# Gates of the first 128 prompt tokens written by 128 indirect adding DMAs instead of one-hot matrix products, with the dot products moved later

## The chip, the cores and the metric

The kernel runs on one core of a Trainium2 chip. The metric is the device time of one execution in microseconds (us): three runs of the kernel before took 2962.08 to 2964.57 us, with a median of 2962.67 us.

## The reference

One layer of a decoder is computed for 256 prompt tokens and 64 sample tokens. Its last part is a mixture of single-neuron experts (PEER): each token has 8 heads, each head picks 16 of 128 x 128 experts by two half keys, and the gates are a softmax over the 16 scores:

```python
v1, i1 = lax.top_k(s1, PEER_TOPK)
v2, i2 = lax.top_k(s2, PEER_TOPK)
cand  = v1[..., :, None] + v2[..., None, :]      # 16 x 16 candidates
cidx  = i1[..., :, None] * PEER_NKEYS + i2[..., None, :]
sv, si = lax.top_k(cand, PEER_TOPK)
eidx  = jnp.take_along_axis(cidx, si, axis=-1)   # 16 experts a head
gate  = jax.nn.softmax(sv, axis=-1)
act   = jax.nn.gelu(jnp.einsum('td,thkd->thk', xb, wu[eidx]))
coef  = gate * act
out   = jnp.einsum('thk,thkd->td', coef, wv[eidx])
```

Everything is float32. With 256 prompt tokens nearly every expert is wanted by somebody, so the kernel multiplies the prompt tokens with all 16,384 rows of `wu` and `wv` and weighs the products by a gate matrix that is zero nearly everywhere. Only the 64 sample tokens gather their own rows.

## The kernel before, in words

There are no automatic schedules: each engine has its program, written in order, and semaphores tie them together. Every float32 product is three matmuls of split operands. Weights come in blocks of 128x1024 (512 KB) in the order of use: SyncE (SP) loads a block into one of four slots of `raw`, ScalarE (ACT) makes its high half (`split_hi`, L688), VectorE (DVE) the low half (`split_lo`, L1050), TensorE (PE) multiplies (`stream`, L1759 to L1761). A slot is loaded again when its low half is made; ACT waits with a block until PE has released the block four before.

The stages are memory keys and values, the input projection (320 columns), gates, attention, output projections, the query projection, the U stage, the V stage. The change touches these:

- **Input projection.** From 230.3 us on ACT also copies the results to `hb` (L761, 44 tiles). GpSimd (POOL) copies sample states from HBM to HBM meanwhile (L575).
- **Selection.** DVE picks the experts in four steps of two heads (`select`, L1566), among its splits. A step works on five row tiles: two heads x two halves of the prompt tokens, and the sample tokens, which take one tile for both heads. `R` then holds first key, second key and gate; `r_done` counts the steps. The steps end in the query projection and the first third of the U stage.
- **U stage.** 128 key tiles, each two weight blocks or 48 matmuls of 256 columns. ACT applies GELU (L1005) and stores the result to `act_d`.
- **Gates of the prompt tokens.** In U tile 46 PE turns `R` (L2243, six transposes). From tile 52 to 115 each tile carries one group of four tokens: DVE and ACT build one-hot matrices of the first key and of the second key times the gate (`set_hot`, L1685 and L1689; `gate_hot`, L970 and L974), PE multiplies them (`spread`, L2254), ACT copies the 4 x 128 x 128 gates to `gd` (L985). Every eight groups are one store of 2 MB to `gd_d` (L988), a matrix [8 blocks of 32 tokens, 128, 128 x 32].
- **Sample rows.** POOL gathers 64 tiles of 128 rows of `wu` (L667, 1 MB each, ring of three), DVE takes the dot products (`dot`, L1555, one a tile). Of the 64 dots 18 stand inside the selection, the other 46 in U tiles 44 to 115. `row_used` lets POOL ask for the next row tile. In the V stage the same ring carries rows of `wv` (L1742).
- **V stage.** SP loads `act_d` and `gd_d` back in chunks (L518, L521), DVE multiplies them (L1697), and PE multiplies the result with `wv`.

Of the kernel before, what the change touches and what calls it, by code (L numbers as in the profile page):

```python
# [34 lines left out]
P = 128  # L35
# [37 lines left out]
TURN_U, GROUP_U, GROUPS = 46, 52, NP // 4  # L73
DOT_U, DOT_TILES = 44, 72
# [12 lines left out]
def group_at(k):  # L87

    return k - GROUP_U if GROUP_U <= k < GROUP_U + GROUPS else None
# [64 lines left out]
def build(nc, a, o):  # L154
    ctx = ExitStack()
    with ctx:
# [3 lines left out]
        def sem(name):  # L160
            return ctx.enter_context(nc.semaphore(name))
# [15 lines left out]
        iota16 = sb("iota16", [P, TOPK])  # L177
        slope = sb("slope", [P, G * HG])
# [62 lines left out]
        def over(name, offset, shape, dt=F32):  # L241
# [49 lines left out]
        minus_g = over("minus_g", 65536, [P, NP])  # L291
# [9 lines left out]
        T = over("T", 115200, [P, 3, NP])  # L301
# [23 lines left out]
        m_hi_done, m_lo_done, m_root, r_turned_m = sem("m_hi_done"), sem("m_lo_done"), sem("m_root"), sem("r_turned_m")  # L325
# [42 lines left out]
        h_turned, h_kept, x_turned, x_kept, upper_set = (  # L368
            sem("h_turned"), sem("h_kept"), sem("x_turned"), sem("x_kept"), sem("upper_set"))
# [8 lines left out]
        gd_stored = [sem("gd_stored0"), sem("gd_stored1")]  # L378
        chunk_loaded = [sem("chunk_loaded0"), sem("chunk_loaded1")]
# [61 lines left out]
        def _(sp):  # L441
# [120 lines left out]
        def _(pool):  # L562
            for dst, name in ((ident, "ident"), (iota, "iota"), (iota16, "iota16"), (slope, "slope")):
                pool.dma_start(dst[:], a[name]).then_inc(const_loaded, 16)
# [78 lines left out]

            pool.wait_ge(v_done, NB)
# [15 lines left out]
            for part, table in enumerate((a["u_rows"], a["v_rows"])):  # L660
                for j in range(SLOTS):
                    m = part * SLOTS + j
                    if part == 0 and j % TOPK == 0:
                        pool.wait_ge(idx_set, j // TOPK + 1)
                    if m >= ROWS:
                        pool.wait_ge(row_used, m - ROWS + 1)
                    pool.indirect_dma_start(  # L667
                        out=rows[:, m % ROWS, :], out_offset=None, in_=table,
                        in_offset=bass.IndirectOffsetOnAxis(ap=idx[:, j:j + 1], axis=0)
                    ).then_inc(row_loaded[m % ROWS], 16)  # L670
# [8 lines left out]
        def _(act):  # L679
# [76 lines left out]
            with act.Fori(0, 22) as i:  # L756
# [206 lines left out]
            def gate_hot(m):  # L963

                if m == 0:
                    act.wait_ge(t_set, 1)
                act.wait_ge(hot_used, m + 1)
                for t in range(2, 4):
                    tok = slice(4 * m + t, 4 * m + t + 1)
                    A(hot[:, m % 2, 1, t, :], iota[:], ACT.Abs, bias=T[:, 1, tok], scale=-1.0)  # L970
                act.drain()
                for t in range(2, 4):
                    tok = slice(4 * m + t, 4 * m + t + 1)
                    last = A(hot[:, m % 2, 1, t, :], hot[:, m % 2, 1, t, :], ACT.Relu, bias=T[:, 2, tok],  # L974
                             scale=minus_g[:, tok])
                last.then_inc(hot_gated, 1)

            def keep_group(m):

                half = m // 8 % 2  # L980
                if m % 8 == 0 and m >= 16:
                    act.wait_ge(gd_stored[half], 16 * (m // 16))
                act.wait_ge(hot_used, m + 3)
                out = strided(gd[:, half, :, :], 4 * (m % 8), [[1, 4], [32, PK]])
                act.copy(out, ps[:, 2 + m % 2, :].rearrange("p (t i) -> p t i", t=4)).then_inc(g_spread, 1)  # L985
                if m % 8 == 7:
                    act.wait_ge(g_spread, m + 3)
                    act.dma_start(gd_d[m // 8], gd[:, half].rearrange("p i t -> p (i t)")).then_inc(gd_stored[half], 16)  # L988
# [50 lines left out]
        def _(dve):  # L1039
# [25 lines left out]
            dve.sem_inc(normed, 1)  # L1065
            dve.memset(ones[:], 1.0).then_inc(dve_set, 1)
# [30 lines left out]
            for t in range(MEMK_BLOCKS // 2):  # L1097
                split_lo(Place(2 * t + 4))
                if t < 3:
                    add_squares(t + 1, NM)  # L1100
                if 4 <= t < 7:
                    add_squares(t + 1, NT)
                split_lo(Place(2 * t + 5))
                if t == 3:
                    dve.wait_ge(m_root, 1)
                    dve.reciprocal(rms_m[:, 1, :], rms_m[:, 0, :]).then_inc(m_root, 1)
                    dve.drain()
                    for k in range(3):
                        keep_key(k)
                if t == 5:  # L1110
                    dve.wait_ge(r_turned_m, 1)
# [447 lines left out]
            def dot_between(step):  # L1559

                if step:
                    next_lo()
                    dot()
                next_lo()

            def select(step):  # L1566
# [16 lines left out]
                dot_between(step)  # L1583
# [13 lines left out]
                dot_between(step)  # L1597
# [19 lines left out]
                dot_between(step)  # L1617
# [10 lines left out]
                for half in range(2):  # L1628
                    TT(eq[:], strided(iota16[:, :], 0, [[0, 5], [0, TOPK], [1, TOPK]]),
                       strided(cabf[:, :, :, :], half * 5 * TOPK, [[TOPK, 5], [1, TOPK], [0, TOPK]]), ALU.is_equal)  # L1630
                    next_lo()
                    dve.drain()
                    TT(eq[:], eq[:], strided(tif[:, :, :], half * TOPK, [[2 * TOPK, 5], [0, TOPK], [1, TOPK]]),
                       ALU.mult)
                    dot_between(step)
# [13 lines left out]
                dot_between(step)  # L1649
# [6 lines left out]
                            ).then_inc(h_kept, 1)  # L1656
# [5 lines left out]
            dve.tensor_copy(x_rep[:, BLK:D].rearrange("p (u n) -> p u n", u=2), ps[:, 6:8, :]).then_inc(x_kept, 1)  # L1662
# [7 lines left out]
            early = dotted  # L1670
            print("select ends before U tile", first_u, "dots", dotted)

            def set_tokens():

                dve.wait_ge(r_turned, 1)
                for t in range(2):
                    dve.tensor_copy(T[:, :, t * P:(t + 1) * P],
                                    ps[:, 4 + t, 0:3 * P].rearrange("p (k n) -> p k n", k=3))
# [29 lines left out]
            for k in range(first_u, P):  # L1708
# [10 lines left out]
                for j in due(k, DOT_U, DOT_TILES, early, SLOTS):  # L1719
                    dot()  # L1720
# [35 lines left out]
        def _(pe):  # L1756
# [41 lines left out]
            for t in range(MEMK_BLOCKS // 2):  # L1798
# [13 lines left out]
                if t == 4:  # L1812
                    pe.wait_ge(m_root, 2)
                    pe.wait_ge(const_loaded, 16 * 4)
                    for tt in range(2):
                        last = pe.transpose(ps[:, 5, tt * P:(tt + 1) * P], rms_m[:, 1, tt * P:(tt + 1) * P], ident[:])
                    last.then_inc(r_turned_m, 1)
# [363 lines left out]
            def turn_sample():  # L2181

                pe.wait_ge(h_kept, 1)
# [7 lines left out]
            def score(step):  # L2191

                pe.wait_ge(bank_free, taken(WQ_T + 4 * step + 3))
                pe.wait_ge(x_kept, 1)
# [43 lines left out]
            def turn_slots():  # L2238

                pe.wait_ge(r_done, STEPS)  # L2240
                for t in range(2):
                    for kind in range(3):
                        last = pe.transpose(ps[:, 4 + t, kind * P:(kind + 1) * P],  # L2243
                                            R[:, kind, 2 * t:2 * t + 2, :, :].rearrange("p h s k -> p (h s k)"),
                                            ident[:])
# [49 lines left out]
def _lay_out(inp):  # L2295
# [62 lines left out]
    a["iota"] = c(np.broadcast_to(np.arange(P, dtype=np.float32), (P, P)))  # L2358
    a["iota16"] = c(np.broadcast_to(np.arange(TOPK, dtype=np.float32), (P, TOPK)))
# [56 lines left out]
```

## Time and profile before

| what | value |
|---|---|
| median of three runs | 2962.67 us |
| the profiled execution | 2961.37 us, its span 2959.8 us |
| busy PE, DVE, ACT, POOL | 98%, 68%, 47%, 8% of the span |
| mean granted clock | 0.994 of full speed |
| DMA | 855 MB, 289 GB/s over the span |

The span runs from the first to the last instruction of the profiled execution; 1.57 us lie outside. U tile 0 ends near 1452 us, tile 127 near 2247 us, and the V stage takes the rest. Matmul records overlap (their ends are modelled), so the distance of two starts is read and not a record's length.

### The profile page before, as it was taken

The page shows a single profiled execution, that of the slowest core. Times are in us where ns is not written, and L with a number is a line of the kernel's source. Part 1 is how long each engine was busy: PE and PEld are TensorE (multiplying, and loading weights), DVE is VectorE, ACT ScalarE, POOL GpSimd, SP SyncE. Part 2 cuts the span into 40 slices and gives each one's busy share as a digit, 9 for nine tenths or more (in the row PEclk, how much of TensorE's full clock was granted, in tenths as well). Part 3 has the DMA queues.
Part 4 walks back from the last instruction along what each step waited for, and adds up shares of the span by engine and source line. Part 5 has one row for each costly group of instructions (what it writes and reads, how often), then busy time and mean ns, then how long its engine had stood idle before and what let it go on. Part 6 is the DMA issues. An engine that isn't in the chain of part 4 may idle for free.

```text
span 2959.8 us, 53749 instructions
## 1 busy us (share of the span) xinstructions
PE 2913.1 (98%) x20940; PEld 2720.3 (92%) x20940; DVE 2022.7 (68%) x2981; ACT 1377.1 (47%) x1861; POOL 239.2 (8%) x277
## 2 busy tenths in 40 slices
PE   8999999999899999999999999999999999999999
PEld 7999999978798899989999999999998888888887
DVE  6638888763333366555899867777755878777875
ACT  5443333654433243443444457777754444444443
POOL 0000000010000011000111111011100111111100
PEclk9999999999999999999999999999999999999999
DMA  7678885367789888767877778888878999999994
GB/s 248 235 269 289 280 279 183 132 252 268 258 306 362 323 302 309 266 212 263 291 286 278 291 286 311 319 312 318 332 285 289 349 352 339 355 347 341 348 341 150
DMA packets 227496, 855.01 MB, mean 289 GB/s; under 512 B 24624, under 2 KB 47168, under 8 KB 205536
## 3 DMA queue, kind: packets, MB, share of 16 engines
q1 hardware_dynamic: 182768, 563.68, 53.2%
q0 software_dynamic: 26368, 245.00, 22.5%
q10 hardware_dynamic: 18160, 43.56, 3.9%
q8 instruction: 138, 2.26, 0.3%
q14 instruction: 62, 0.51, 0.1%
HBM read 800.44 MB, written 139.26 MB: 317 GB/s over the span
## 4 chain that ended last, share of the span: by engine, by line
PE 94%; DMA 3%; DVE 2%; ACT 1%; issue 0%; SPq 0%; DVEq 0%; ACTq 0%
PE ps L1759 21%; PE ps L1760 21%; PE ps L1761 21%; PE ps L2291 8%; PE ps L2290 8%; PE ps L2289 8%; PE ps L2254 2%; DMA raw<-in_w_gate_oproj 1%; PE ps L1952 1%; DMA kv<-in_k_units 1%; DMA raw<-in_w_memk 1%; PE ps L1947 1%; DVE w_lo L1050 0%; PE ps L2065 0%; ACT w_hi L688 0%
## 5 line engine op out<-in xcount | busy, mean ns | idle before, releaser
L1759 PE MATMUL ps<-xs_hi,w_hi 128*128 128x320 f32 (+1 forms) x4416 | 1328.8, 301 | 5.5 <-DVE xs_lo L1539 4.1
L1760 PE MATMUL ps<-xs_lo,w_hi 128*128 128x320 f32 (+1 forms) x4416 | 1313.1, 297 | 0.0
L1761 PE MATMUL ps<-xs_hi,w_lo 128*128 128x320 f32 (+1 forms) x4416 | 1313.0, 297 | 0.0
L1050 DVE TENSOR_TENSOR w_lo<-raw,w_hi 128x1024 fp32r<-128x1024 f32 x612 | 747.3, 1223 | 658.0 <-ACT w_hi L688 650.9
L688 ACT ACTIVATE w_hi<-raw 128x1024 fp32r<-128x1024 f32 x612 | 646.9, 1059 | 1047.8 <-PE ps L1761 965.0
L1759 PEld LDWEIGHTS ps<-xs_hi,w_hi 128*128 128x128 f32 x4416 | 839.8, 190 | 25.9 <-issue 21.9
L1760 PEld LDWEIGHTS ps<-xs_lo,w_hi 128*128 128x128 f32 x4416 | 840.1, 190 | 0.4
L1761 PEld LDWEIGHTS ps<-xs_hi,w_lo 128*128 128x128 f32 x4416 | 839.7, 190 | 0.0
L2291 PE MATMUL ps<-w_hi,cf_lo 128*128 128x512 f32 x1024 | 403.5, 394 | 0.0
L2290 PE MATMUL ps<-w_lo,cf_hi 128*128 128x512 f32 x1024 | 401.4, 392 | 0.0
L2289 PE MATMUL ps<-w_hi,cf_hi 128*128 128x512 f32 x1024 | 397.4, 388 | 0.0
L2290 PEld LDWEIGHTS ps<-w_lo,cf_hi 128*128 128x128 f32 x1024 | 192.2, 188 | 45.0
L2289 PEld LDWEIGHTS ps<-w_hi,cf_hi 128*128 128x128 f32 x1024 | 192.2, 188 | 43.0
L2291 PEld LDWEIGHTS ps<-w_hi,cf_lo 128*128 128x128 f32 x1024 | 192.5, 188 | 38.2
L1730 DVE TENSOR_TENSOR w_lo<-raw,w_hi 128x1024 fp32r<-128x1024 f32 x128 | 158.0, 1234 | 78.8 <-ACT w_hi L1023 78.6
L1023 ACT ACTIVATE w_hi<-raw 128x1024 fp32r<-128x1024 f32 x128 | 135.7, 1060 | 155.4 <-PE ps L2291 155.4
L1730 DVE TENSOR_TENSOR w_lo<-raw_more,w_hi 128x1024 fp32r<-128x1024 f32 x124 | 153.1, 1235 | 70.9 <-ACT w_hi L1023 70.8
L1023 ACT ACTIVATE w_hi<-raw_more 128x1024 fp32r<-128x1024 f32 x124 | 131.5, 1060 | 145.7 <-PE ps L2291 145.7
L1742 DVE SCALAR_TENSOR_TENSOR acc_s<-rows,coef,acc_s 128x2048 f32<-128x2048 f32 x64 | 150.5, 2352 | 6.3 <-issue 0.4
L1555 DVE SCALAR_TENSOR_TENSOR rows<-rows,x_rep 128x2048 f32<-128x2048 f32 x64 | 146.2, 2285 | 0.0
L667 POOL DMA_INDIRECT rows<-in_u_rows,idx x64 | 86.7, 1355 | 619.4 <-DVE rows L1555 618.6
L1180 DVE SCALAR_TENSOR_TENSOR cc<-ue,prm,cc x240 | 115.6, 482 | 26.6 <-issue 26.6
(324 smaller groups left out, 2416.0 us busy)
## 6 DMA issues: line engine op xcount, KB each, us to landing
raw<-in_w_u SPq DMA_DIRECT2D x256, 512.0 KB, 4.6
raw<-in_w_gate_oproj SPq DMA_DIRECT2D x136, 512.0 KB, 5.9
raw<-in_w_v SPq DMA_DIRECT2D x132, 512.0 KB, 6.7
raw_more<-in_w_v SPq DMA_DIRECT2D x124, 512.0 KB, 5.7
raw<-in_w_proj SPq DMA_DIRECT2D x120, 512.0 KB, 4.9
o_sw_k<-in_sw_k POOLq DMA_DIRECT2D x32, 1020.0 KB, 7.7
o_sw_v<-in_sw_v POOLq DMA_DIRECT2D x32, 1020.0 KB, 7.3
kv<-in_k_units SPq DMA_DIRECT2D x104, 256.0 KB, 6.1
```

Source lines behind the costliest of these rows:

```text
L688: A(w_hi[:, s, :], raw[:, s, :], ACT.Copy).then_inc(hi_done, 1)
L1023: A(w_hi[:, n % 4, :], slot, ACT.Copy).then_inc(hi_done, 1)
L1050: TT(w_lo[:, s, :], raw[:, s, :], w_hi[:, s, :].bitcast(F32), ALU.subtract).then_inc(lo_done, 1)
L1555: last = STT(out=rows[:, j % ROWS, :], in0=rows[:, j % ROWS, :], scalar=1.0, in1=x_rep[:], op0=ALU.mult, op1=ALU.mult, accum_out=dots[:, j ...
L1730: TT(w_lo[:, n % 4, :], slot, w_hi[:, n % 4, :].bitcast(F32), ALU.subtract).then_inc(lo_done, 1)
L1742: last = STT(out=acc_s[:], in0=rows[:, m % ROWS, :], scalar=coef[:, j:j + 1], in1=acc_s[:], op0=ALU.mult, op1=ALU.add)
L1759: pe.matmul(out, a_hi, b_hi, start=start, stop=False)
L1760: pe.matmul(out, a_hi, b_lo, start=False, stop=False)
L1761: return pe.matmul(out, a_lo, b_hi, start=False, stop=stop)
L2289: pe.matmul(out, cf_hi[:, i % 3, tok], w_hi[:, n % 4, w], start=False, stop=False)
L2290: pe.matmul(out, cf_hi[:, i % 3, tok], w_lo[:, n % 4, w], start=False, stop=False)
L2291: last = pe.matmul(out, cf_lo[:, i % 3, tok], w_hi[:, n % 4, w], start=False, stop=i == P - 1)
```

## The change

The gates of prompt tokens 0 to 127 no longer go through one-hot products. The first half of `gd_d` is cleared during the input projection by eight stores of 1 MB from the ACT queue, whose source is `iota`, zeroed by DVE at the start and loaded with its numbers only afterwards. In each selection step DVE computes for each of the two heads and 16 picks the place of the token's gate in `gd_d` (`g_at`), and POOL adds the gates there by 32 indirect DMAs, each of 128 single elements, one a token. The adds of one head wait until all adds before them have landed, since two heads of a token may pick one expert.

Tokens 128 to 255 keep the one-hot products: 32 groups instead of 64, in every second tile from 52 to 114. PE turns `R` for them alone (three transposes). The dots leave the selection: all 64 stand in tiles 50 to 119. POOL asks for three row tiles first, makes 96 adds, and then asks for a row tile after every second add. SP waits for all 128 adds before it loads chunks.

```diff
-TURN_U, GROUP_U, GROUPS = 46, 52, NP // 4
-DOT_U, DOT_TILES = 44, 72
+TURN_U, GROUP_U, GROUPS = 46, 52, NP // 8
+ADDS, ALONE, PACE = 2 * STEPS * TOPK, 96, 2
+Z_PARTS = 8
+DOT_U, DOT_TILES = 50, 70
...
 def group_at(k):
-    return k - GROUP_U if GROUP_U <= k < GROUP_U + GROUPS else None
+    m = k - GROUP_U
+    return m // 2 if m in range(0, 2 * GROUPS, 2) else None
...
+            sp.wait_ge(gates_added, 16 * ADDS)
             for c in range(2):
-                sp.wait_ge(gd_stored[c], 16 * (NP // 64))
+                sp.wait_ge(gd_stored[c], 16 * (NP // 128))
...
+            pool.wait_ge(gates_zeroed, 16 * Z_PARTS)
+            pool.dma_start(iota[:], a["iota"]).then_inc(const_loaded, 16)
             pool.wait_ge(v_done, NB)
...
+            def add_gates(step, head, k):
+                pool.indirect_dma_start(
+                    out=gate_rows, out_offset=bass.IndirectOffsetOnAxis(ap=g_at[:, step, head, k:k + 1], axis=0),
+                    in_=R[:, 2, head, step, k:k + 1], in_offset=None, compute_op=ALU.add).then_inc(gates_added, 16)
+            for j in range(ROWS):
+                ask_row()
+            added = 0
+            for step in range(STEPS):
+                pool.wait_ge(r_done, step + 1)
+                for head in range(2):
+                    if added:
+                        pool.wait_ge(gates_added, 16 * added)
+                    for k in range(TOPK):
+                        add_gates(step, head, k)
+                        added += 1
+                        if added > ALONE and added % PACE == 0 and rows_asked < SLOTS:
+                            ask_row()
+            while rows_asked < 2 * SLOTS:
+                ask_row()
...
+            act.wait_ge(dve_set, 2)
+            by_part = gd_d.rearrange("b (h p) n -> (b h) p n", h=2)
+            with act.Fori(0, Z_PARTS) as i:
+                act.dma_start(by_part[bass.ds(i, 1)].rearrange("o p (c n) -> (o p) c n", n=P),
+                              strided(iota[0:P // 2, :], 0, [[0, PK * 32 // P], [1, P]])).then_inc(gates_zeroed, 16)
+                keep_projections(i)
+            with act.Fori(Z_PARTS, 22) as i:
+                keep_projections(i)
...
-            def dot_between(step):
+            def split_between(step):
                 if step:
                     next_lo()
-                    dot()
                 next_lo()
...
+                STT(out=g_atf[:], in0=R[:, 0, 0:2, step, :], scalar=float(PK), in1=R[:, 1, 0:2, step, :],
+                    op0=ALU.mult, op1=ALU.add)
+                dve.drain()
+                TS(g_atf[:], g_atf[:], 32.0, token_at[:, 0:1], ALU.mult, ALU.add)
+                dve.drain()
+                dve.tensor_copy(g_at[:, step], g_atf[:])
...
-                for j in due(k, DOT_U, DOT_TILES, early, SLOTS):
+                for j in due(k, DOT_U, DOT_TILES, 0, SLOTS):
                     dot()
```

`ask_row` is the gather of before with its waits (a slot free by `row_used`), as a function; `keep_projections` is the loop body that held L761. `token_at` is a new small constant.

## Rows read from the trace of the kernel before

**Rows 1.** Page: busy time and share of the span, each engine.
```profile
PE 2913.1 (98%) x20940; PEld 2720.3 (92%) x20940; DVE 2022.7 (68%) x2981; ACT 1377.1 (47%) x1861; POOL 239.2 (8%) x277
```

**Rows 2.** Page: chain that ended last, by engine.
```profile
PE 94%; DMA 3%; DVE 2%; ACT 1%; issue 0%; SPq 0%; DVEq 0%; ACTq 0%
```

**Rows 3.** Windows of the U stage: length, busy us by engine, clock, DMA share, GB/s.
```profile
1640.00:1680.00 40.00, 39.97 (x334) 39.77 (x333) 39.08 (x66) 20.18 (x34) 5.05 (x3) 1.00 0.74 268
1760.00:2160.00 400.00, 400.00 (x3372) 400.00 (x3372) 301.07 (x381) 293.42 (x483) 47.23 (x39) 1.00 0.85 317
```

**Rows 4.** Chain in order of time, U stage: start us, length us, what.
```profile
1720.11 0.66 PE ps L2243 x6
1761.07 0.89 PE ps L2254 x8
...
2179.80 0.89 PE ps L2254 x8
```

**Rows 5.** Timeline of ACT: GELU of consecutive U tiles without and with a group.
```profile
1599.93 0.36 ACT L1005 ACTIVATE gelu_st<-ps 128x256 f32<-128x256 f32 x1
1605.69 0.36 ACT L1005 ACTIVATE gelu_st<-ps 128x256 f32<-128x256 f32 x1
...
1901.71 0.37 ACT L1005 ACTIVATE gelu_st<-ps 128x256 f32<-128x256 f32 x1
1908.35 0.37 ACT L1005 ACTIVATE gelu_st<-ps 128x256 f32<-128x256 f32 x1
```

**Rows 6.** Groups of DVE instructions: count, busy us, mean ns, idle before.
```profile
L1050 DVE TENSOR_TENSOR w_lo<-raw,w_hi 128x1024 fp32r<-128x1024 f32 x612 | 747.3, 1223 | 658.0 <-ACT w_hi L688 650.9 <-issue 5.3
L1555 DVE SCALAR_TENSOR_TENSOR rows<-rows,x_rep 128x2048 f32<-128x2048 f32 x64 | 146.2, 2285 | 0.0
L1685 DVE TENSOR_TENSOR hot<-iota,T 128x512 f32<-128x512 f32 x64 | 43.9, 686 | 0.0
L1689 DVE TENSOR_SCALAR hot<-iota,T 128x128 f32<-128x128 f32 x128 | 38.3, 342 | 0.0
```

**Rows 7.** Line L1647, end of each selection step.
```profile
L1647 DVE TENSOR_TENSOR R<-ce,tz x4: 234/234/236, 1439.6 to 1680.8; 128x80 f32<-128x80 f32 x4
```

**Rows 8.** Line L667: ns min/median/max of the gathers, their landing.
```profile
L667 POOL DMA_INDIRECT rows<-in_u_rows,idx x64: 939/1578/1865, 1447.9 to 2152.2; - x64
...
DMA to landing us min/median/max: 5.4/7.5/14.4
```

**Rows 9.** Timeline of POOL: third gather of the first three, two later ones.
```profile
1450.97 0.94 POOL L667 DMA_INDIRECT rows<-in_u_rows,idx  x1 [0.31 <-issue]
...
1785.90 0.94 POOL L667 DMA_INDIRECT rows<-in_u_rows,idx  x1 [12.35 <-DVE rows L1555]
1799.46 1.84 POOL L667 DMA_INDIRECT rows<-in_u_rows,idx  x1 [12.62 <-DVE rows L1555]
```

**Rows 10.** Timeline of DVE around the two later gathers.
```profile
1785.96 1.23 DVE L1050 TENSOR_TENSOR w_lo<-raw,w_hi 128x1024 fp32r<-128x1024 f32 x1 [0.34 <-ACT w_hi L688]
...
1799.26 1.23 DVE L1050 TENSOR_TENSOR w_lo<-raw,w_hi 128x1024 fp32r<-128x1024 f32 x1 [0.33 <-ACT w_hi L688]
```

**Rows 11.** Waits from 1760 to 2160 us: total, times, longest.
```profile
ACT w_hi L688 <- DMA raw<-in_w_u: 5.0, 4, 3.3
```

**Rows 12.** DMA issues from 1760 to 2160 us: count, size, us to landing.
```profile
raw<-in_w_u SPq DMA_DIRECT2D x121, 512.0 KB, 5.5
```

**Rows 13.** Windows of the V stage and of the input projection, columns as in Rows 3.
```profile
2600.00:2660.00 60.00, 60.00 (x264) 49.24 (x263) 47.69 (x50) 27.06 (x33) 6.71 (x6) 1.00 0.96 359
2384.00:2396.00 12.00, 12.00 (x54) 9.82 (x53) 9.30 (x10) 5.12 (x7) 0.94 (x1) 1.00 1.02 402
240.00:300.00 60.00, 60.00 (x411) 60.00 (x411) 50.58 (x114) 20.82 (x26) 4.39 (x9) 1.00 0.80 278
```

**Rows 14.** DMA queue of SP, two windows of 12 us: packets, MB, share.
```profile
q1 hardware_dynamic: 965, 3.49, 73.7%
q1 hardware_dynamic: 1925, 3.69, 82.9%
```

More of the change, by code:

```diff
@@ L290, in build @@
         gelu_st = over("gelu_st", 61440, [P, 2, 2, NP])
-        minus_g = over("minus_g", 65536, [P, NP])
+        minus_g = over("minus_g", 65536, [P, P])
         rows = over("rows", 69120, [P, ROWS, D])
@@ L300, in build @@
         idxf = over("idxf", 114944, [P, SLOTS])
-        T = over("T", 115200, [P, 3, NP])
+        T = over("T", 115200, [P, 3, P])
+        g_at = over("g_at", 116736, [P, STEPS, 2, TOPK], U32)
+        g_atf = over("g_atf", 117248, [P, 2, TOPK])
         gd = over("gd", 20480, [P, 2, PK, 32])
@@ L562, in _ @@
         def _(pool):
-            for dst, name in ((ident, "ident"), (iota, "iota"), (iota16, "iota16"), (slope, "slope")):
+            for dst, name in ((ident, "ident"), (iota16, "iota16"), (token_at, "token_at"), (slope, "slope")):
                 pool.dma_start(dst[:], a[name]).then_inc(const_loaded, 16)
@@ L659, in _ @@
             pool.memset(acc_s[NB * NS:P, :], 0.0).then_inc(upper_set, 1)
[L660 to L670, printed above, removed]
+            rows_asked = 0
@@ new lines, in ask_row @@
+            def ask_row():
+                nonlocal rows_asked
+                part, j = divmod(rows_asked, SLOTS)
+                if part == 0 and j % TOPK == 0:
+                    pool.wait_ge(idx_set, j // TOPK + 1)
+                if rows_asked >= ROWS:
+                    pool.wait_ge(row_used, rows_asked - ROWS + 1)
+                pool.indirect_dma_start(
+                    out=rows[:, rows_asked % ROWS, :], out_offset=None, in_=(a["u_rows"], a["v_rows"])[part],
+                    in_offset=bass.IndirectOffsetOnAxis(ap=idx[:, j:j + 1], axis=0)
+                ).then_inc(row_loaded[rows_asked % ROWS], 16)
+                rows_asked += 1
@@ L755, in _, with keep_projections @@
             act.wait_ge(bank_free, taken(PROJ_T + 2 * CT - 1))
-            with act.Fori(0, 22) as i:
+            def keep_projections(i):
                 n = Place(PROJ0 + 4 * CT, (4, i))
@@ L965, in gate_hot @@
                 if m == 0:
+                    act.wait_ge(const_loaded, 16 * 5)
                     act.wait_ge(t_set, 1)
@@ L987, in keep_group @@
                     act.wait_ge(g_spread, m + 3)
-                    act.dma_start(gd_d[m // 8], gd[:, half].rearrange("p i t -> p (i t)")).then_inc(gd_stored[half], 16)
+                    act.dma_start(gd_d[NP // 64 + m // 8], gd[:, half].rearrange("p i t -> p (i t)")).then_inc(gd_stored[half], 16)
             def make_hi(i):
@@ L1582, in select @@
                 last.then_inc(t_read, 1)
-                dot_between(step)
+                split_between(step)
                 dve.drain()
@@ L1596, in select @@
                    strided(tv[:, :, :], TOPK, [[2 * TOPK, 5], [0, TOPK], [1, TOPK]]), ALU.add)
-                dot_between(step)
+                split_between(step)
                 dve.drain()
@@ L1616, in select @@
                 assert PICKED[step] == ahead, (step, ahead)
-                dot_between(step)
+                split_between(step)
                 dve.drain()
@@ L1634, in select @@
                        ALU.mult)
-                    dot_between(step)
+                    split_between(step)
                     dve.drain()
@@ L1648, in select @@
                    ).then_inc(r_done, 1)
-                dot_between(step)
+                split_between(step)
             next_lo()
@@ L1669, in _ @@
             first_u = (ahead - WQ_BLOCKS - 4) // 2
-            early = dotted
-            print("select ends before U tile", first_u, "dots", dotted)
             def set_tokens():
[L1675 to L1678, printed above, removed]
+                dve.wait_ge(r_turned, 2)
+                dve.wait_ge(const_loaded, 16 * 5)
+                dve.tensor_copy(T[:], ps[:, 4, 0:3 * P].rearrange("p (k n) -> p k n", k=3))
                 dve.drain()
@@ L1816, in _ @@
                         last = pe.transpose(ps[:, 5, tt * P:(tt + 1) * P], rms_m[:, 1, tt * P:(tt + 1) * P], ident[:])
-                    last.then_inc(r_turned_m, 1)
+                    last.then_inc(r_turned, 1)
             pe.wait_ge(bank_free, taken(2))
@@ L2240, in turn_slots @@
                 pe.wait_ge(r_done, STEPS)
[L2241 to L2245, printed above, removed]
+                for kind in range(3):
+                    last = pe.transpose(ps[:, 4, kind * P:(kind + 1) * P],
+                                        R[:, kind, 2:4, :, :].rearrange("p h s k -> p (h s k)"), ident[:])
                 last.then_inc(r_turned, 1)
@@ L2358, in _lay_out @@
     a["iota"] = c(np.broadcast_to(np.arange(P, dtype=np.float32), (P, P)))
+    tokens = np.arange(P)
+    at = (tokens // 32 * (P * PK * 32) + tokens % 32).astype(np.float32)
+    a["token_at"] = c(np.broadcast_to(at[:, None], (P, TOPK)))
     a["iota16"] = c(np.broadcast_to(np.arange(TOPK, dtype=np.float32), (P, TOPK)))
```

22 lines of the change are left out of this document (14 added, 8 removed).

## The prediction, made before the changed kernel was run

> **What bounds the kernel now.** I read the page first: PE is busy for 98% of the span [rows 1] and 94% of the chain of work that ended last is PE [rows 2]. The reader is to see that a microsecond taken from any other engine is worth nothing unless PE waited for it. The windows of the U stage come next, because nearly everything the change edits lies there: from 1760 to 2160 us PE is busy for 400.00 of 400.00 us at a granted clock of 1.00, which is the level of 2.4 GHz, with DVE at 301 and ACT at 293 us [rows 3]. So this stage has PE as its only limit. Then the chain in order of time, for the price of a group: eight records of L2254 (four products) hold it for 0.89 us, first at 1761.07 and last at 2179.80 us, 64 times in all [rows 4]. The GELU starts show the same without the modelled ends: 5.76 us from tile to tile without a group, 6.64 us with one [rows 5]. The difference, 0.88 us, is a group's whole price on PE.
>
> **The change part by part.**
>
> *One-hot groups.* 32 of 64 groups go: 32 x 0.89 = 28.5 us of PE, in a stage where PE never waits. Their DVE and ACT work goes too, off the path. The remaining groups stand in every second tile, with the same waits of one tile's lead.
>
> *Transposes.* Six become three: 0.66 us [rows 4] becomes 0.33, so 0.3 us.
>
> *Dots moved.* DVE loses 18 dots of 2.285 us [rows 6] in the selection, six in each of three steps or 13.7 us a step, and gains three small operations a step for the places (0.23 us each by the last operation of a step [rows 7], under 1 us with their drains). PE waited for 0.03 of 40 us there although DVE was busy for 39.08 [rows 3], so nothing is gained either. In tiles 50 to 119 a tile lasts 5.76 + 0.89 x 32/70 = 6.17 us, and DVE has two splits (2.45), 64/70 dots (2.09) and half a group, of 0.686 + 2 x 0.342 us [rows 6], or 0.69: 5.2 us of 6.17. A tile with dot and group has 6.1 of 6.65, one with a dot alone 4.7 of 5.76. It fits; cost nothing. Were DVE late for good, the excess would go to PE one for one.
>
> *Adds on POOL.* The trace has no adding DMA. The nearest row is the gather of 128 rows: 0.94 to 1.87 us of POOL, median 1.58 [rows 8], with 0.31 us between two [rows 9]; I take the median, since an add reads as many indices and makes as many pieces. The steps end from 1439.6 to 1680.8 us, 80.4 us apart [rows 7]. 32 adds are 32 x 1.89 = 60 us and two waits for landing of 7.5 us [rows 8], 75 us: a step's adds end before the next step's begin. At the upper ends, 32 x 2.18 + 2 x 14.4 = 98 us, the first 96 end near 1450 + 294 = 1744 us, about where dot 0 starts (tile 51, 1742 us by the spacing), and the ring holds three rows by then. The last 32 go two to a dot. A dot comes every 6.17 x 70/64 = 6.75 us; two adds and a gather take 3 x 1.89 = 5.7 us, at most 3 x 2.18 = 6.5 by the longest gather. POOL keeps pace; cost nothing. Behind the waiting POOL stand only the gathers, behind these DVE's dots, and behind a late dot the split that PE needs. The new wait of SP for all adds stands before the first chunk, where the V loads queue behind it; the last add comes with dot 15 in tile 67, 60 tiles earlier.
>
> *A price of POOL that the mean hides.* The gather at 1785.90 us took 0.94 us, the one at 1799.46 took 1.84 [rows 9]. DVE's split started at 1785.96, just after the first, and at 1799.26, just before the second [rows 10]; the second ended 0.9 us after that split was over. So a gather that comes second waits out DVE's operation. The Trainium skill, SBUF — State Buffer, Who interferes with whom, has this as a rule: a DVE instruction with two SBUF inputs contends with a GpSimd instruction that reads SBUF, and the one that comes second waits. The trace agrees with 1.84 against 0.94 us. The dot has two SBUF inputs as well and lasts 2.29 us, so an add may take up to 0.94 + 2.29 = 3.2 us, which gives the first rival.
>
> *DMA load.* Tiles 50 to 119 now move 73.4 MB of weights, 61 row tiles (64.0 MB), 9.2 MB of activations and four stores of gates (8.4 MB): 155 MB in 70 x 6.17 = 432 us, or 359 GB/s, against 317 at a share of 0.85 now [rows 3]. The V stage moves 359 GB/s at 0.96 with PE busy for 60.00 of 60 us, and a stretch of 12 us moved 402 [rows 13], so it can be borne. Weights have time: a slot is loaded again when its low half is made and wanted four blocks later, 12.3 us less some 2.5 us for both halves; the landing is 5.5 us [rows 12], and ACT waited only 5.0 us in 400 for it [rows 11]. The Trainium skill, DMA: Bandwidth & Descriptors, Where 436 GB/s comes from, puts the HBM side at about 358 GB/s for a core. By that figure the stage would need 155/358 = 433 us, an estimate that adds 1 us and leaves nothing for the adds. The 402 GB/s of the trace speak against it as a hard limit here. An add's own load I bound by packets: 141.5 engine-us for 852 pieces of 4 KB are 0.166 us each (3.49 MB, 73.7% of 16 engines x 12 us), and in the second window 1024 pieces of 1 KB are what is left, 52 us or 0.051 each [rows 14]. 128 elements cost between nothing and, as 4 KB pieces, 1.33 us of all engines; I take the 1 KB price, 0.41 us, 12% of the share at two in 6.75 us. With 0.94 that is some 6% too much for 16 dots (108 us), 6.5 us of delay, which the slack of the landings takes up: nothing. At the upper end 39% too much is added and about 36 us are late.
>
> *Clearing.* Eight stores of 1 MB in pieces of 512 B lie beside eight rounds of four blocks (14 us each: 411 matmuls in 60 us [rows 13], 24 a block). At 0.025 to 0.051 us a piece each takes 3.3 to 6.5 us of all engines, 23 to 47% on top of 0.80: a backlog of 4 to 30 us in 112 us. Most of it meets the state copies, which only the end waits for. A weight has some 11.5 us there. Cost nothing; upper end 10 us.
>
> *Sum.* -28.5 - 0.3 = -28.8 us. The profiled execution took 2961.37 us (span 2959.8 and 1.57 around it): 2932.6 us. The median of the runs shown lies 1.3 us above it, so 2934 us.
>
> **The rivals.**
>
> *A: POOL paces the dots, slower than before.* If DVE's operations come first nearly always, two adds and a gather take up to 3 x (3.23 + 0.31) = 10.6 us against a dot's 6.75. Sixteen times 3.9 us are 62 us; the ring absorbs what a row has spare, three dots (20.2 us) less asking and landing (9.4), so 11. 51 us of DVE stall reach PE: 2985 us. It decides above a round of 6.75 + (28.8 + 11)/16 = 9.2 us, 2.8 us an instruction. For it: DVE will be busy for 84% of these tiles. Against it: no gather took over 1.87 us [rows 8], though most came right behind a dot. An adding DMA that is much slower in the engines (the 36 us above) ends here too, at 2970 us.
>
> *B: the transfers get in the way, yet the kernel gets faster.* Adds, gathers and weights together exceed the engines in tiles 50 to 67, or the clearing delays weights in the projection: 5 to 15 us lost, near 2944 us. For it: 359 GB/s at 0.96 leave little. Against it: slack in the landings, and the V stage runs so without a stall.
>
> *C: the products weren't on the path.* If PE waits for the next split where the group stood, nothing is gained: 2962 us. Against it: tiles without a group are 0.88 us shorter, with the same splits [rows 5].
>
> **How the numbers follow.** The forecast has 66% (2930 to 2938), B 18% (2938 to 2956), A 9%, C and a B that eats all 4%, and 3% for a gain larger than the sum. A change of 0.2% (5.9 us) is what a measurement of this kernel can tell from none. Faster: 66 + 18 + 3 - 1 = 86%; within 0.2%: 5%; slower: 9%. The range 2930 to 2947 leaves out A, C, the upper part of B and the small lower tail, some 20%.
>
> **What would show it.** L2254 with half its records, still 0.89 us a group; tiles 5.76 and 6.65 us apart in turn from 52 to 114; PE busy for all of 400 us there; DVE below 39 of 40 us in the selection; POOL's adds near 1.6 us, in bursts behind each step; no wait of L1555 for rows; the share of DMA near 0.95 in tiles 50 to 119. The prediction is wrong if DVE waits for rows or PE for splits in tiles 50 to 70, if adds take over 2.8 us, or if PE idles between 230 and 345 us.

## The result and the profile after

The changed kernel takes 2927.81 us (median; 2925.84 to 2929.61), the kernel before 2962.38 us beside it (2960.07 to 2964.57): the ratio is 0.9881, with a 95% interval of 0.9869 to 0.9893. That is 34.6 us faster. I had forecast 2934 us, a gain of 28.8 us, and a range that began at 2930: the direction was right, the size too small, and the time lies below the range.

The profiled execution took 2928.68 us, 32.7 less than the one before. The windows of the same stretches as in [rows 3] and [rows 13], same columns, in the kernel after:

```profile
240.00:300.00 60.00, 60.00 (x411) 60.00 (x410) 50.90 (x114) 21.88 (x27) 4.38 (x9) 1.00 1.03 366
1640.00:1680.00 40.00, 39.97 (x333) 39.77 (x332) 34.94 (x66) 20.76 (x33) 31.88 (x17) 1.00 0.77 206
1760.00:2160.00 400.00, 399.42 (x3348) 399.22 (x3347) 319.73 (x342) 230.07 (x348) 138.75 (x89) 1.00 0.97 363
2600.00:2660.00 60.00, 60.00 (x267) 49.70 (x266) 47.88 (x52) 26.73 (x33) 9.92 (x6) 1.00 0.95 354
```

The reader is to see two things. In the U stage (third line) PE is no longer busy for all of 400 us, and the DMA share rose from 0.85 to 0.97. And the V stage, in which the change edits nothing, shows 267 matmuls in 60 us where it showed 264. Over a longer stretch, before (first fence) and after (second):

```profile
2300.00:2800.00 500.00, 500.00 (x2186) 410.24 (x2185) 400.42 (x417) 223.87 (x273) 58.85 (x51) 1.00 0.93 347
```

```profile
2300.00:2800.00 500.00, 500.00 (x2207) 414.25 (x2206) 402.06 (x421) 223.12 (x276) 77.44 (x52) 1.00 0.94 350
```

PE never waits in either and the clock is the same, so the matmuls themselves follow each other faster: over the 3072 of the stage the mean distance of two starts fell from 0.2289 to 0.2267 us, from 549.3 to 544 cycles of 2.4 GHz. The chain in order of time gives the stages, before and after (start, length, what):

```profile
1761.07 0.89 PE ps L2254 x8
...
2244.05 7.14 PE ps L2277 x64
```

```profile
1720.98 0.33 PE ps L2295 x3
...
1761.62 0.89 PE ps L2305 x8
...
1774.02 0.89 PE ps L2305 x8
...
1851.05 14.15 DMA raw<-in_w_u
...
1867.71 11.38 DMA raw<-in_w_u
...
2156.29 14.15 DMA raw<-in_w_u
...
2218.17 7.15 PE ps L2328 x64
```

| stretch | before | after | difference | forecast |
|---|---|---|---|---|
| up to the first group | 1761.07 | 1761.62 | +0.6 | -0.3 |
| first group to V stage | 482.98 | 456.55 | -26.4 | -28.5 |
| V stage to the end of the span | 715.75 | 708.93 | -6.8 | 0 |

The first line is not a finding: the first group started anywhere from 1759.7 to 1765.0 us in the profiles of the experiments. The second is the forecast less 2 us, and the chain shows where they are: it runs through three landings of weights, and the two largest gaps between matmuls, 0.86 and 1.02 us from start to start, stand at 1879.64 and 2170.82 us, behind the second and the third of them. The third is missing from my sum altogether.

### The profile page after: what moved, and what is told of

The parts are those of the page before. It is cut to its first block, busy times and chain, and to the rows that moved or that the text cites. A ratio compares the mean times of both kernels' runs of the same rounds, so it can differ in the third digit from the quotient of the medians.

```text
span 2927.1 us, 53085 instructions
## 1 busy us (share of the span) xinstructions
PE 2879.6 (98%) x20681; PEld 2692.4 (92%) x20681; DVE 1985.4 (68%) x2897; ACT 1292.8 (44%) x1701; POOL 519.5 (18%) x406
## 4 chain that ended last, share of the span: by engine, by line
PE 91%; DMA 5%; DVE 2%; ACT 1%; issue 0%; SPq 0%; DVEq 0%; ACTq 0%
PE ps L1812 21%; PE ps L1814 21%; PE ps L1813 21%; PE ps L2342 8%; PE ps L2340 8%; PE ps L2341 8%; DMA raw<-in_w_u 1%; DMA kv<-in_k_units 1%; DMA raw<-in_w_gate_oproj 1%; PE ps L2305 1%; PE ps L2005 1%; DMA raw<-in_w_memk 1%; PE ps L2000 1%; DVE w_lo L1100 1%; ACT w_hi L727 1%; PE ps L2118 0%
## 5 line engine op out<-in xcount | busy, mean ns | idle before, releaser
L1100 DVE TENSOR_TENSOR w_lo<-raw,w_hi 128x1024 fp32r<-128x1024 f32 x612 | 746.8, 1224 | 664.6 <-ACT w_hi L727 657.2
L690 POOL DMA_INDIRECT gd_d<-R,g_at x128 | 259.7, 2029 | 62.5 <-issue 43.3
L680 POOL DMA_INDIRECT rows<-in_v_rows,idx x64 | 93.4, 1459 | 581.6 <-DVE acc_s L1795 564.8
L1606 DVE SCALAR_TENSOR_TENSOR rows<-rows,x_rep 128x2048 f32<-128x2048 f32 x64 | 146.2, 2284 | 0.0
```

The costliest lines, as they stand in the source:

```text
L690: pool.indirect_dma_start(out=gate_rows, out_offset=bass.IndirectOffsetOnAxis(ap=g_at[:, step, head, k:k + 1], axis=0), in_=R[:, 2, head, ...
L1100: TT(w_lo[:, s, :], raw[:, s, :], w_hi[:, s, :].bitcast(F32), ALU.subtract).then_inc(lo_done, 1)
```

## Experiments

My theory for the V stage came from the one thing that the change does to every later tile: the new constant `token_at` takes 64 bytes a partition and shifts what is allocated after it. `cf_hi` and `cf_lo`, the two tiles of coefficients that are the stationary operands of the V stage (the ones that PE holds while the other operand streams past), moved from byte 166976 and 212544 to 167040 and 212608, from 64 to 128 modulo 256. The `w` tiles, which stream against them, stand at 128 modulo 256 in both kernels. Four kernels test this; `before` ran beside them with 2964.12 us.

**The kernel before with 64 unused bytes.**

```diff
         iota16 = sb("iota16", [P, TOPK])
+        pad = sb("pad", [P, TOPK])
```


> The kernel before with one unused tile of 64 bytes a partition allocated where the changed kernel has its new constant, so that every tile behind it lies 64 bytes higher; nothing else differs. Theory (layout: the V stage's matmuls start 0.2289 us apart in the kernel before and 0.2267 in the changed one because its stationary operands cf_hi and cf_lo came to lie on a multiple of 128 bytes): the spacing falls to 0.2267 us, 3072 matmuls x 0.0022 = 6.8 us less, 2955.6 us. Rival (the spacing comes from the new program's order or traffic: other instructions of PE, other DMAs): spacing stays at 0.2289, 2962.4 us.

Measured: 2957.12 us, ratio 0.9976 (0.9967 to 0.9985). 64 bytes that nobody uses make the old kernel 7.0 us faster.

**The kernel before with the two tiles alone moved.**

```diff
-        cf_hi = over("cf_hi", 56320, [P, 3, NP], F32R)
-        cf_lo = over("cf_lo", 101888, [P, 3, NP], F32R)
+        cf_hi = over("cf_hi", 56384, [P, 3, NP], F32R)
+        cf_lo = over("cf_lo", 101952, [P, 3, NP], F32R)
```


> The kernel before with cf_hi and cf_lo alone moved up by 64 bytes, to a multiple of 128; all other tiles stay. Theory (it is the address of the stationary operand): 0.2267 us between matmuls of the V stage, 6.8 us less, 2955.6 us. Rival (another of the shifted tiles does it, such as those that DVE, ACT or the DMAs use beside the matmuls): 0.2289 us, 2962.4 us.

Measured: 2956.72 us, ratio 0.9976 (0.9965 to 0.9986). Moving these two tiles alone gives the whole gain, so nothing else that shifted is needed for it.

**The kernel after with another 64 bytes** (the same `pad`, tiles at 192 modulo 256).

> The changed kernel with another unused tile of 64 bytes, so that cf_hi and cf_lo lie at 64 past a multiple of 128 again (192 past one of 512, where the kernel before had 64). Theory (multiples of 128 are what counts): 0.2289 us between matmuls of the V stage, 6.8 us more than the changed kernel, 2934.6 us. Rival (layout does not matter, or another power of two does): 0.2267 us, 2927.8 us.

Measured: 2948.48 us, ratio 0.9952 (0.9938 to 0.9966), so 20.7 us slower than after: three times the size that I expected. In the V stage:

```profile
2300.00:2800.00 500.00, 500.00 (x2144) 400.71 (x2144) 393.65 (x409) 222.16 (x269) 81.65 (x51) 1.00 0.90 339
```

The starts are 0.2333 us apart, 560 cycles; 3072 matmuls x 0.0067 us are 20.5 us, all of the loss. So there are more than two prices.

**The kernel before with only `cf_hi` moved** (`over("cf_hi", 56384, ...)`, `cf_lo` left).

> The kernel before with cf_hi alone moved up by 64 bytes; cf_lo stays. cf_hi is the stationary operand of two of three matmuls. Theory (each load pays for its own address): two thirds of the gain, 4.5 us less, 2957.9 us, spacing 0.2274 us. Rival (the loss is one of a pair of operands together, or of the slower one): nothing (2962.4 us) or all of it (2955.6 us).

Measured: 2971.17 us, ratio 1.0026 (1.0016 to 1.0036), slower by 7 us. Neither theory had this: with `cf_hi` at the good address and `cf_lo` at the old one the spacing is 0.2311 us, worse than with both at the old one. So each load doesn't simply pay for its own tile's address.

**The kernel after with the two tiles back at 64 modulo 256.**

```diff
-        cf_hi = over("cf_hi", 56320, [P, 3, NP], F32R)
-        cf_lo = over("cf_lo", 101888, [P, 3, NP], F32R)
+        cf_hi = over("cf_hi", 56768, [P, 3, NP], F32R)
+        cf_lo = over("cf_lo", 102336, [P, 3, NP], F32R)
```


> The changed kernel with the two coefficient tiles cf_hi and cf_lo, the stationary operands of the value stage, put back to where they stood modulo 512 bytes before the change (64 instead of 128); nothing else moves. Theory (the value stage's gain is the tiles' address alone): its matmul starts are 0.2289 us apart again (0.2267 after), the kernel takes 2927.8 + 6.8 = 2934.6 us, which is the size that the change has without its layout. Rival (the value stage gained from something else in the change, and the address is an accident of the kernel before): 2928 us.

Measured: 2935.1 us (2932.96 to 2937.98), ratio 0.9908 (0.9891 to 0.9924), the spacing 0.2289 us again:

```profile
2300.00:2800.00 500.00, 500.00 (x2186) 410.24 (x2185) 400.13 (x416) 224.03 (x274) 77.58 (x51) 1.00 0.93 346
```

This is the change without its accident of layout: 27.3 us.

**Which addresses are good.** Four slots of 1088 bytes give four successive coefficient blocks four residues in one run. The edit, here begun at 128; a second kernel begins 256 bytes higher (56576 and 102144), a third 32 higher:

```diff
-        cf_hi = over("cf_hi", 56320, [P, 3, NP], F32R)
-        cf_lo = over("cf_lo", 101888, [P, 3, NP], F32R)
+        cf_hi = over("cf_hi", 56320, [P, 4, NP + 16], F32R)
+        cf_lo = over("cf_lo", 101888, [P, 4, NP + 16], F32R)
...
-                            pe.matmul(out, cf_hi[:, i % 3, tok], w_hi[:, n % 4, w], start=False, stop=False)
+                            pe.matmul(out, cf_hi[:, i % 4, tok], w_hi[:, n % 4, w], start=False, stop=False)
```


> The changed kernel with four slots of 1088 bytes for cf_hi and for cf_lo in place of three of 1024, so that the tiles of four successive coefficient blocks stand at 128, 192, 256 and 320 modulo 512. Theory (the residue of the stationary tile sets the spacing of the matmuls, whatever the distance of the slots): 24 matmuls of a block at 128 are 0.2267 us apart, at 192 0.2333 us; 256 and 320 are not known, between 0.2133 (512 cycles at 2.4 GHz) and 0.2400. Rival (the spacing goes by the distance of two tiles read one after the other, which is the same here as after, 45568 bytes): all four blocks 0.2267 us apart.

> As the kernel with slots of 1088 bytes, begun 256 bytes higher: the tiles of four successive blocks stand at 384, 448, 0 and 64 modulo 512. Theory: the block at 64 is 0.2289 us a matmul, as before the change; 384, 448 and 0 are not known. If only the residue modulo 256 counts, 384 and 448 give 0.2267 and 0.2333 us and 0 the same as 256 in the other sweep. Rival (the distance of the two tiles): all four 0.2267 us.

> The changed kernel with four slots of 1088 bytes for cf_hi and cf_lo, begun 32 bytes higher than in the sweep that began at 128: the tiles of four successive blocks stand at 160, 224, 32 and 96 modulo 256. The two sweeps before gave 560, 549.3, 544 and 560 cycles of 2.4 GHz a matmul at 0, 64, 128 and 192. Theory 1 (a step function of the residue in steps of 64 bytes, so that an address between two of them costs what the lower one does): 160 gives 544, 224 gives 560, 32 gives 560, 96 gives 549.3; mean 553.3 cycles, V stage as in the sweeps. Theory 2 (any address that is no multiple of 64 bytes costs a further step): 560 or more at all four, the V stage some 20 us longer than in the changed kernel.

Measured, one run each: 2942.58, 2939.59 and 2947.6 us. The timeline of PE in the first of them, the first matmul of five successive blocks, 24 matmuls apart:

```profile
2249.20 0.39 PE L2340 MATMUL ps<-w_hi,cf_hi 128*128 128x512 f32 x1
...
2254.65 0.40 PE L2340 MATMUL ps<-w_hi,cf_hi 128*128 128x512 f32 x1
...
2260.25 0.39 PE L2340 MATMUL ps<-w_hi,cf_hi 128*128 128x512 f32 x1
...
2265.82 0.39 PE L2340 MATMUL ps<-w_hi,cf_hi 128*128 128x512 f32 x1
...
2271.33 0.39 PE L2340 MATMUL ps<-w_hi,cf_hi 128*128 128x512 f32 x1
```

The block at 128 takes 5.45 us (545 cycles a matmul), at 192 5.60 (560), at 0 5.57 (557), at 64 5.51 (551); the step to the next block is in each. The whole stage has 553.4 cycles a matmul, the mean of these four. The block at 0 stays at 557 in all its 32 turns, so the 560 that the third sweep's expectation gives for it is 3 too many. The kernel begun 256 bytes higher gives the same four blocks, so a shift by 256 bytes changes nothing. The third, at 160, 224, 32 and 96, takes 560 to 561 cycles in all four: a staircase in steps of 64 bytes (theory 1 of that run) falls, and theory 2 holds in its lower bound.

**Everything moved together.** Is it the tile's own address, or its place against the `w` tiles that stream?

```diff
+        pad = sb("pad", [P, 32])
         w_hi = sb("w_hi", [P, 4, BLK], F32R)
```


> The changed kernel with 128 unused bytes in front of w_hi, so that w_hi, w_lo and every tile behind them, the cf tiles and the split activations among them, stand 128 bytes higher: 0 instead of 128 modulo 256. Stationary and moving tiles keep their distances. Theory 1 (the stationary tile's own address counts, 128 modulo 256 is the good one): the value stage goes to 560 cycles a matmul (0.2333 us, +20.5 us), and the other stages, whose stationary tiles w_hi and w_lo now stand at 0 too, pay the same 16 cycles on each of their some 13,600 matmuls of w against xs or cc, 6.7 ns each, some 90 us: 320-column matmuls 0.1533 us apart instead of 0.1467, the kernel 3020 to 3040 us. Theory 2 (what counts is where the stationary tile stands to the moving one): nothing changes, 2928 us.

Measured: 2927.6 us (2926.35 to 2930.41), ratio 0.9884 (0.9868 to 0.9901), spacing 0.2267 us. The tiles stand at 0 modulo 256, which took 557 cycles in the sweep and takes 544 here, where `w_hi` and `w_lo` stand at 0 as well. By the first theory the V stage alone would have lost (557 - 544) x 3072 cycles, some 17 us. So the stationary tile's own address doesn't set the price; its distance from the streaming tile fits all runs. Other distances with the `w` tiles at 0 were not run:

| `cf` minus `w`, modulo 256 | us a matmul | cycles | seen in |
|---|---|---|---|
| 0 | 0.2267 | 544 | after, everything moved, 64 bytes before |
| 192 | 0.2289 | 549.3 | before, after with the tiles back |
| 0 for `cf_hi`, 192 for `cf_lo` | 0.2311 | 554.7 | `cf_hi` alone moved |
| 64 | 0.2333 | 560 | 64 bytes after, sweeps |
| 128 | 0.232 | 557 | blocks of the first two sweeps |
| odd multiples of 32 | 0.2333 to 0.234 | 560 to 561 | third sweep |

Four of these values are 544 + 16 x 0, 1/3, 2/3 and 1 cycles, as if one, two or all three of the three matmuls of a product paid 16 cycles. The traces don't bear that out: before the change the starts within a product stand 226, 229 and 232 ns apart on the average, so no single matmul carries the 16 cycles (6.7 ns), and 557 is none of the four. What PE does there, and why the mixed case costs more than either tile's place alone, stays open.

**Where the 2 us of the U stage went.** First the adds alone, left out:

```diff
-            sp.wait_ge(gates_added, 16 * ADDS)
...
-                    if added:
-                        pool.wait_ge(gates_added, 16 * added)
                     for k in range(TOPK):
-                        add_gates(step, head, k)
```


> The changed kernel with the 128 adding DMAs left out (the matrix is cleared and stored, the groups and the dots stay as changed; the gates of the first 128 tokens are left out of the result). Theory: the change's own work on TensorE is worth 28.8 us and the adds and the crowded DMA queues give about 2 us back, in the weights of the stage over U that came late (456.55 us from its first group to the value stage); without the adds that stretch takes about 454.5 us and the kernel about 2926 us. Rival 1 (the adds cost nothing, the late weights come from the row gathers that now start in U's tile 50): 2927 to 2929 us, the stretch 456.5 us. Rival 2 (the adds delay more than shows, by GpSimd's and the queues' share): below 2922 us.

Measured: 2928.86 us, ratio 0.9885 (0.9869 to 0.9902); from the first group to the V stage 456.28 us. The theory falls, its first rival holds: 128 adds cost nothing that can be measured. ACT still waited for weights, 67.5 us in all from 1761 to 2220, against 66.9 in the kernel after. Then the gathers:

```diff
+                if part == 0 and j >= ROWS:
+                    pool.dma_start(rows[:, rows_asked % ROWS, 0:16], a["u_rows"][0:P, 0:16]
+                                   ).then_inc(row_loaded[rows_asked % ROWS], 16)
+                else:
...
```


> The changed kernel with 61 of the 64 gathers of U rows replaced by a DMA of 64 bytes a partition (the dots are taken over stale rows, so that sample's part of the result is left out; the adds, the groups and all waits stay). Theory (the 1 to 2 us that the stage over U loses from its first group on are weights held up by the row gathers, which the change gathers into tiles 50 to 119): that stretch takes 454.5 us, the share of the DMA engines in it falls from 0.96 to below 0.85, and the kernel is 1 to 2 us faster, 2926 to 2927 us. Rival (TensorE, faster by 14 per cent in every second tile, now asks for weights faster than the one queue brings them, gathers or not): the stretch stays at 456 us.

Measured: 2925.72 us (2924.84 to 2926.26), ratio 0.9875 (0.9860 to 0.9890); the stretch takes 454.61 us, the forecast's 454.5. Its windows:

```profile
1761.00:1880.00 119.00, 119.00 (x999) 119.00 (x998) 97.67 (x105) 70.52 (x108) 66.81 (x46) 1.00 0.72 213
1880.00:2160.00 280.00, 280.00 (x2349) 280.00 (x2348) 223.88 (x237) 161.27 (x242) 22.02 (x41) 1.00 0.62 215
```

PE is busy throughout, the share of the DMA engines is 0.62 to 0.72, and ACT waits for no weights of this stage. So without the gathers neither the adds nor the faster PE hold up the weights. But the gathers don't do it alone. In the kernel after, ACT's four longest waits, 23 of the 66.9 us from 1761 to 2220 us, end 13 to 14 us after the four stores of 2 MB of gates, which ACT issues at 1851.0, 1951.0, 2050.3 and 2149.5 us:

```profile
L1038 ACTq DMA_DIRECT2D gd_d<-gd x4: 368/372/377, 1851.0 to 2149.5; - x4
```

```profile
1865.22 1.06 ACT L727 ACTIVATE w_hi<-raw 128x1024 fp32r<-128x1024 f32 x1 [6.07 <-DMA raw<-in_w_u]
...
1965.06 1.06 ACT L727 ACTIVATE w_hi<-raw 128x1024 fp32r<-128x1024 f32 x1 [5.83 <-DMA raw<-in_w_u]
...
2063.73 1.06 ACT L727 ACTIVATE w_hi<-raw 128x1024 fp32r<-128x1024 f32 x1 [5.24 <-DMA raw<-in_w_u]
...
2163.70 1.06 ACT L727 ACTIVATE w_hi<-raw 128x1024 fp32r<-128x1024 f32 x1 [5.97 <-DMA raw<-in_w_u]
```

The same four waits, 4.9 to 6.3 us, stand in the kernel without the adds; in the one without the gathers the four stores are there and ACT waits for none of these weights. So the longest waits take a store and the crowded gathers together. Smaller or moved stores were not tried.

**More of the same: 192 tokens by adds.**

```diff
-TURN_U, GROUP_U, GROUPS = 46, 52, NP // 8
-ADDS, ALONE, PACE = 2 * STEPS * TOPK, 96, 2
-Z_PARTS = 8
+TURN_U, GROUP_U, GROUPS = 46, 52, NP // 16
+ADDS, ALONE, PACE = 4 * STEPS * TOPK, 144, 2
+Z_PARTS = 12
...
-                for head in range(2):
-                    if added:
+                for head in (0, 2, 1, 3):
+                    if added and head < 2:
```


> The changed kernel with the gates of 192 of the 256 tokens by adds (128 more adds, of 64 partitions each; 12 parts cleared; 16 one-hot groups, in every fourth key tile). Theory (a group removed is 0.89 us, adds are free while GpSimd ends before the value stage's first chunk is loaded): 2927.8 - 16 x 0.89 = 2913.6 us, or up to 2917 if the weights come later still. GpSimd: adds of 64 partitions at 1.0 to 2.0 us, so that it ends between 2000 and 2150 us, before the value stage. Rival (GpSimd's instructions now pace the dots or the chunk's load): its last add lands after 2200 us, TensorE waits at the head of the value stage, 2930 us or more.

Measured: 2957.16 us, ratio 0.9978 (0.9967 to 0.9987): 29 us slower than after. The adds in one row (ns min, median, max; first and last start), POOL's timeline up to the first gather behind the ring of three, and who waited, from 1400 to 2300 us:

```profile
L691 POOL DMA_INDIRECT gd_d<-R,g_at x256: 1414/1901/6393, 1453.5 to 2172.2; - x128
```

```profile
1791.42 1.55 POOL L691 DMA_INDIRECT gd_d<-R,g_at  x1 [0.30 <-issue]
1793.28 1.42 POOL L691 DMA_INDIRECT gd_d<-R,g_at  x1 [0.30 <-issue]
1795.00 1.42 POOL L691 DMA_INDIRECT gd_d<-R,g_at  x1 [0.30 <-issue]
1796.72 1.00 POOL L680 DMA_INDIRECT rows<-in_u_rows,idx  x1 [0.30 <-issue]
```

```profile
DVE rows L1607 <- DMA rows<-in_u_rows,idx: 113.7, 33, 31.0
...
PE ps L1815 <- DVE w_lo L1101: 32.6, 4, 25.4
```

Here POOL has left the 128-partition adds of a head (1.55 us undisturbed) for those of 64 partitions (1.42 us): half the elements save next to nothing, so 256 adds keep POOL behind. The first gather that follows the three of the ring is asked for at 1796.72 us, behind the adds, 44 us after the first dot; DVE waits for rows, once for 31.0 us and 82.7 us in the 32 other waits, and PE behind DVE. The stretch from the first group on takes 497 us where the theory had 442; this is from the profiled execution, with 2969.57 us the longest of eleven and 12 us above their median. That is my prediction's rival A, reached by twice the adds, and the rival of this run in kind; its place was the dots and not the head of the V stage, and the last add started at 2172 us, not after 2200. That POOL asks for rows only after 144 adds was my choice and makes the wait of 31 us; how much an earlier point would win was not tried.

## Why the prediction was wrong, step by step

**The step that failed is the sum.** It holds terms only for instructions that the change adds, removes or moves, so the V stage stands in it with nothing. The new constant was costed nowhere, and its 64 bytes were worth 6.8 us through the distance of two tiles. The trace of before could not show the price, since every V matmul there paid it alike; 549.3 cycles for 512 columns, where the projection's 320 columns take 352 by its spacing, was the only hint, 37 against 32 above the columns, and I didn't work it out. With the tiles back the kernel takes 2935.1 us: 1.1 from the forecast and inside the range. What lies below the range is the accident of layout; I had given 3% to a gain larger than the sum, and had no mechanism for it.

**One-hot groups: right.** 32 groups are left, 0.89 us each, 12.41 us from one to the next, as 5.76 + 6.65. **Transposes: right**, 0.33 us.

**Dots and DVE: right.** DVE's busy time in the selection fell from 39.08 of 40 us to 34.94 without a gain, and the dot waited for no row. The groups that answer to [rows 6] (L1050 is now L1100, L1555 is L1606):

```profile
L1100 DVE TENSOR_TENSOR w_lo<-raw,w_hi 128x1024 fp32r<-128x1024 f32 x612 | 746.8, 1224 | 664.6 <-ACT w_hi L727 657.2
L1606 DVE SCALAR_TENSOR_TENSOR rows<-rows,x_rep 128x2048 f32<-128x2048 f32 x64 | 146.2, 2284 | 0.0
```

**Adds on POOL: mis-sized, harmless.** I took 1.58 us an add; the row after (count, busy us, mean ns, idle before) has 2.03, and no add over 3.01:

```profile
L690 POOL DMA_INDIRECT gd_d<-R,g_at x128 | 259.7, 2029 | 62.5 <-issue 43.3 <-DMA gd_d<-R,g_at 19.2
```

The six waits between heads took 3.2 us each, where I took 7.5. Where POOL paces, two adds and a gather go round so:

```profile
1762.24 0.99 POOL L680 DMA_INDIRECT rows<-in_u_rows,idx  x1 [0.30 <-issue]
1763.54 1.94 POOL L690 DMA_INDIRECT gd_d<-R,g_at  x1 [0.30 <-issue]
1765.78 1.88 POOL L690 DMA_INDIRECT gd_d<-R,g_at  x1 [0.30 <-issue]
1767.96 1.31 POOL L680 DMA_INDIRECT rows<-in_u_rows,idx  x1 [0.31 <-issue]
```

A round lasts 5.7 to 6.7 us there, just inside the 6.75 us between two dots: rival A did not come, with little to spare, and the longer kernel shows what lies behind that margin. The longest add, 3.01 us, lies under the 3.2 that I had bounded from a gather that waits out a dot. It lies over the 2.8 that I had named as a sign of being wrong; that price was worked out for every instruction of a round, and only two of the 128 adds took more. (A small slip in the reading behind the 3.2: the gather at 1799.46 us ended 0.8 us after the split, not 0.9 [rows 9, rows 10].)

**DMA load: nothing forecast, 1 to 2 us measured.** ACT waited 5.0 us for weights in [rows 11]; after, from 1761 to 2160 us:

```profile
ACT w_hi L727 <- DMA raw<-in_w_u: 44.6, 20, 6.1
```

and the landing of a weight block rose from 5.5 us [rows 12] to 7.4. The slack took most of it up; the chain carries the rest. I had asked whether the mean load of the stage can be borne, and counted the stores into that mean; the waits come where a store of 2 MB lands in one piece. The 0.94 that I took as the share without adds is 0.96 by [rows 3], 0.85 x 359/317, and the stage ran at 0.97. Rival B had the right mechanism but 5 to 15 us, and put it on tiles 50 to 67, where the adds are; the adds cost nothing, and the waits come later. The Trainium skill, DMA: Bandwidth & Descriptors, Where 436 GB/s comes from, has about 358 GB/s for a core; I set it aside because of 12 us at 402 GB/s [rows 13]. Here 400 us ran at 363 GB/s, close to that figure, and the 1 us that it gave is nearer to what was measured than my nothing. No run tells that limit from DMA engines that are nearly full. **Clearing: right**, PE is busy for 60.00 of 60 us beside it at a share of 1.03. Rival C is refuted by the groups' spacing.

## What to carry to other kernels

A constant or a pad that is allocated ahead of matmul operands is part of a change: list which tiles move, and compare the spacing of matmuls in stages that the change doesn't touch before the difference is put down to it. Where matmuls of one shape don't run at one spacing in all stages, try the stationary tile at the streaming tile's residue modulo 256; here that was worth up to 20 us by address alone. When work is moved to an idle engine, its instructions' fixed price sets how far that goes: 128 adds were free, 256 paced the kernel.

## What the runs showed of the hardware

- A 128x128 by 128x512 matmul of this float32 form starts every 544 to 561 cycles on the average, by the place of its stationary tile against the streaming one, modulo 256 bytes, with PE busy all the time and the clock at 1.00.
- An adding indirect DMA takes POOL at least 1.42 us with 64 partitions and 1.55 us with 128: the price is nearly fixed.
- 128 adds of 128 single elements each, the last 30 of them beside the traffic of the dots (356 GB/s from 1761 to 1880 us), delayed nothing that a run without them could show.
- Weight blocks of 512 KB that were asked for beside a store of 2 MB and the gathers landed 14 us later, where the median of the stage is 7.4 us; beside such a store without gathers nothing had to wait.
- A stall of PE can be dearer than its length. In the kernel with 192 tokens by adds PE stood still for 25.45 us; the granted clock was 0.50, the level of 1.2 GHz, from 1786 us of that stall to its end and still from 1806 to 1808 us, when PE was busy again, and 1.00 from 1810 us. The matmuls just behind the stall start 0.21 us apart instead of 0.12, and thirteen such steps are 1.2 us on top of the wait (windows with columns as in [rows 3], then the timeline of PE):

```profile
1786.00:1805.00 19.00, 0.00 (x0) 0.00 (x0) 2.94 (x3) 0.00 (x0) 15.95 (x11) 0.50 0.40 86
1806.00:1808.00 2.00, 2.00 (x11) 2.00 (x11) 1.62 (x2) 0.00 (x0) 1.94 (x1) 0.50 0.78 234
1810.00:1824.00 14.00, 14.00 (x120) 14.00 (x119) 8.45 (x10) 5.76 (x7) 11.56 (x9) 1.00 0.97 326
```

```profile
1779.80 0.28 PE L1816 MATMUL ps<-xs_lo,w_hi 128*128 128x256 f32 x1
1779.92 0.28 PE L1817 MATMUL ps<-xs_hi,w_lo 128*128 128x256 f32 x1
1805.65 0.55 PE L1815 MATMUL ps<-xs_hi,w_hi 128*128 128x256 f32 x1 [25.45 <-DVE w_lo L1101]
...
1806.21 0.41 PE L1817 MATMUL ps<-xs_hi,w_lo 128*128 128x256 f32 x1
1806.42 0.41 PE L1815 MATMUL ps<-xs_hi,w_hi 128*128 128x256 f32 x1
```
